# A first stage of 512 tokens, squares on two engines, two state buffers and gate weights in four loads, in a hybrid decoder layer on eight cores

**Profile.** The page is one execution under the profiler, slowest core; times in us unless marked ns, Lnnn a source line. Parts: engine busy times, 40 slices in busy tenths (PEclk is TensorE's granted clock), DMA queues, the critical chain, the costliest instruction groups (busy, mean ns, idle before and its releaser), DMA issues.

```text
span 1152.2 us, 28942 instructions; the slowest of 8 cores (1138.3 to 1152.2 us)
## 1 busy us (share of the span) xinstructions
PE 1039.1 (90%) x8864; PEld 559.9 (49%) x8864; DVE 757.0 (66%) x1379; ACT 733.1 (64%) x1567; POOL 470.0 (41%) x742
## 2 busy tenths in 40 slices
PE   0579999999999999899995999989899899999996
PEld 0445455555555556455552555555354354444442
DVE  0354778888987888797984988977753233233235
ACT  2473768788887879688775877887562434334333
POOL 2123245556543656537453574656533211111110
PEclk9889999999999999899997999989899999999998
DMA  9965434205230244245305423242834451321124
GB/s 191 224 165 95 81 62 75 57 18 84 52 64 20 43 93 87 43 102 106 96 12 95 105 51 96 44 116 95 223 126 169 143 155 35 134 74 48 63 74 147
DMA packets 58940, 108.30 MB, mean 94 GB/s; under 512 B 12876, under 2 KB 39116, under 8 KB 54888
## 3 DMA queue, kind: packets, MB, share of 16 engines
q0 software_dynamic: 9280, 42.26, 20.3%
q1 hardware_dynamic: 48792, 62.01, 17.3%
q10 hardware_dynamic: 720, 2.18, 0.8%
HBM read 114.17 MB, written 37.08 MB: 131 GB/s over the span
## 4 chain that ended last, share of the span: by engine, by line
PE 73%; DMA 7%; issue 6%; DVE 5%; ACT 4%; SPq 3%; POOL 1%; DVEq 0%; ACTq 0%; POOLq 0%
PE ps_B L1635 15%; PE ps_B L1570 15%; PE ps_B L1790 15%; PE ps_B L1546 5%; PE ps_B L1807 3%; SPq L966 3%; DMA sb_gws<-xsm 3%; PE ps_B L1688 3%; DMA S_p<-sb_arena 2%; PE ps_B L1698 2%; PE ps_B L1695 2%; DMA sb_arena<-gate_weights_bf 1%; ACT L63 1%; PE ps_B L1714 1%; PE ps_B L1721 1%
## 5 line engine op out<-in xcount | busy, mean ns | idle before, releaser
L1570 PE MATMUL ps_B<-sb_hT,sb_wt 128*128 128x512 bf16 x1024 | 263.7, 380 | 2.7 <-DVE sb_arena L2182 1.3
L1635 PE MATMUL ps_B<-sb_hT,sb_arena 128*128 128x512 bf16 x1024 | 265.1, 385 | 0.8 <-ACT sb_arena L1874 0.6
L2151 DVE SCALAR_TENSOR_TENSOR sb_arena<-sb_arena,sb_vecs 128x1024 f32<-128x1024 f32 x144 | 201.2, 1399 | 14.9 <-POOL sb_arena L1303 13.4
L63 ACT ACT_TABLE_LOAD x120 | 154.0, 1283 | 22.0 <-DVE sb_arena L2266 7.8
L1635 PEld LDWEIGHTS ps_B<-sb_hT,sb_arena 128*128 128x128 bf16 x1024 | 90.0, 98 | 84.0 <-issue 8.3
L2011 ACT ACTIVATE sb_arena<-ps_B 128x256 bf16<-128x256 f32 x224 | 87.5, 396 | 63.8 <-PE ps_B L1688 62.1
L1570 PEld LDWEIGHTS ps_B<-sb_hT,sb_wt 128*128 128x128 bf16 x1024 | 88.4, 98 | 78.8 <-issue 6.8
L1225 POOL TENSOR_TENSOR sb_hT<-sb_arena 128x512 bf16<-128x512 f32 x24 | 30.4, 1267 | 173.0 <-DVE sb_arena L2256 173.0
L1790 PE MATMUL ps_B<-sb_hT,sb_arena 128*128 128x512 bf16 x384 | 91.9, 383 | 0.8 <-issue 0.8
L2221 DVE CAST_PREDICATED sb_arena<-sb_mkb,ps_B 128x256 bf16<-128x256 uint16 x160 | 68.7, 432 | 36.0 <-PE ps_B L1698 34.9
L2235 DVE SCALAR_TENSOR_TENSOR sb_arena<-sb_arena,sb_egl,ps_B 128x128 bf16<-128x128 f32 x240 | 74.6, 340 | 25.1 <-PE ps_B L1721 24.6
(11 more groups left out here) (294 smaller groups left out, 2176.4 us busy)
## 6 DMA issues: line engine op xcount, KB each, us to landing
sb_arena<-xp SPq DMA_DIRECT2D x26, 512.0 KB, 5.3
sb_arena<-w_bra POOLq DMA_DIRECT2D x32, 256.0 KB, 5.2
sb_wt<-w_head POOLq DMA_DIRECT2D x8, 1024.0 KB, 11.0
S_s<-sb_arena SPq DMA_DIRECT2D x8, 1024.0 KB, 5.6
y_p<-sb_arena SPq DMA_DIRECT2D x16, 512.0 KB, 2.9
sb_arena<-ada_w POOLq DMA_DIRECT2D x5, 1024.0 KB, 26.2
za_scratch<-sb_arena SPq DMA_DIRECT2D x32, 128.0 KB, 3.0
gate_weights_bf<-w_gate POOLq DMA_DIRECT2D x8, 512.0 KB, 7.9
```

What stands on the lines that cost most here:

```text
L63: self.act.preload_act_table_set(self.SETS[name])
L1570: ins = pe.matmul(out=bank(kind, u, "pa", j, nb)[:, :], lhsT=wt[:, k, j * 128:(j + 1) * 128], rhs=hT[:, k, t0:t0 + 512], start=(k == 0), s ...
L1635: ins = pe.matmul(out=bank(kind, v, f"pa{j}", nb)[:, :], lhsT=wA[:, j, k, :], rhs=hT[:, k, t0:t0 + 512], start=(k == 0), stop=(k == 7))
L2151: d_c[j].up(dve.scalar_tensor_tensor(out=acc, in0=pres[j][:, t:t + HW], scalar=vecs[:, V_CB + t * 24 + ch:V_CB + t * 24 + ch + 1], in1=acc ...
```

**Starting point.**

| what | before |
|---|---|
| median of 3 runs | 1155.44 us (1154.6 to 1208.25) |
| profiled execution, its own time | 1153.7 us |
| its span, slowest core (core 3) | 1152.2 us |
| spans of cores 0 to 7 | 1149.5, 1140.7, 1143.0, 1152.2, 1138.3, 1148.1, 1141.7, 1148.5 us |
| VectorE's wait for the store of `S`, cores 0 to 7 | 8.4, 4.9, 6.2, 14.3, 6.3, 9.2, 5.3, 9.1 us |
| TensorE's wait for gate weights, cores 0 to 7 | 3.7, none, 1.4, 3.5, 1.9, 4.6, 2.9, 6.2 us |
| busy on core 3: PE, DVE, ACT, POOL | 90%, 66%, 64%, 41% |
| PE busy on core 3, 80 to 830 us | 700.18 of 750 us |
| PE busy on core 3, 900 to 1153 us | 238.60 of 253 us |
| first 80 us of core 3 | 16.19 MB by DMA, mean 202 GB/s |

**Computes.**

```python
D_MODEL, SEQ, N_HEADS, HEAD_K, HEAD_V, CHUNK = 1024, 2048, 8, 128, 128, 64
def mixer_layer(x, c, buf_a, buf_b, s0, ...):
    shift, scale, gate = jnp.split(jax.nn.silu(c) @ ada_w + ada_b, 3, axis=-1)
    h = rmsnorm(x, norm_pre) * (1.0 + scale[:, None]) + shift[:, None]
    hA, cA, bA, zA, qkv, zB, beta_raw, alpha_raw, gA, gB = jnp.split(h @ w_in, offs, axis=-1)
    a_conv, new_buf_a = causal_dwconv(cA * hA, buf_a, conv_a_w)               # width 3
    yA = ((bA * a_conv) * jax.nn.silu(zA)) @ w_out_a
    qkv_c, new_buf_b = causal_dwconv(qkv, buf_b, conv_b_w)                    # width 4
    q, k, v = jnp.split(jax.nn.silu(qkv_c), [D_K, 2 * D_K], axis=-1)
    q, k = l2norm(q), l2norm(k)                                               # per head
    beta = sigmoid(beta_raw); g = -exp(a_log) * softplus(alpha_raw + dt_bias)
    # per head and token: S = exp(g) S; S = S + beta k (v - k^T S); o = q^T S, in chunks
    o, S = gated_delta_chunked(q, k, v, beta, g, s0)
    yB = (rmsnorm(o, onorm_w) * jax.nn.silu(zB)) @ w_out_b
    merged = sigmoid(gA) * yA + sigmoid(gB) * yB
    y = x + gate[:, None] * rmsnorm(merged @ w_o, norm_post)
    return y, new_buf_a, new_buf_b, S
```

**Modification.** The first stage ends with block 0 (row tiles 0 to 3); tiles 4 to 7 go through the list as blocks 2 and 3 did before. Odd tiles get their sum of squares on VectorE (`bn_stats`, `bn_aggr` and two small operations), even ones stay on ScalarE. The x loads from tile 4 on are issued after the third load of `ada_w` has landed, and branch A's fourth weight block after the first head's weights. In the list the first unit of branch A and of the projections does all parts of its first half before the second half. `S` is kept in two buffers, and a store is waited for one head later. The gate weights of the tail come in four loads, and a unit waits for the quarter that it reads.

```diff
--- before.py
+++ after.py
...
         self.steps = steps.split()
+        self.first = (first or steps).split()
         self.n = 0
 
     def at(self, unit, step):
-        return unit * len(self.steps) + self.steps.index(step) + 1
+        return unit * len(self.steps) + (self.steps if unit else self.first).index(step) + 1
 
     def all(self, unit):
...
-    def f_tokens(nb):
-        return [("F", n, "ev") for n in range(16 + 8 * nb, 24 + 8 * nb)]
+    def f_tokens(b):
+        return [("F", n, "ev") for n in range(8 * b, 8 * b + 8)] if b else [("F", 0, "in")]
 
     def projs():
         for u in range(2 * NH):
-            for j in JS:
-                for nb in range(2):
-                    first = f_tokens(nb) if u == 1 else [("F", 0, "lh1")] if u == 2 else [("F", nb, "in")] if u == 0 else []
+            for j, nb in [(j, nb) for j in JS for nb in range(2)] if u else [(j, nb) for nb in range(2) for j in JS]:
+                for _ in range(1):
+                    first = f_tokens(2 * u + nb) if u < 2 else [("F", 0, "lh1")] if u == 2 else []
                     if u == 0:
                         first.append(("F", 0, "wh"))
...
+                parts = ((0, "h", "act"), (1, "c", "dve"), (3, "z", "act"), (2, "b", "dve"))
+                for part, nb in [(x, nb) for x in parts for nb in range(2)] if v else [(x, nb) for nb in range(2) for x in parts[:3]] + [(parts[3], nb) for nb in range(2)]:
+                    for j, ev, eng in (part,):
                         load = []
                         if f and b == 0 and nb == 0:
                             yield st("dma", k(f"w{j}"), 9.0, ("A", v - 1, *{0: ("t0", 0), 1: ("t0", 0), 3: ("m", 0), 2: ("m", 1)}[j]))
                             load = [k(f"w{j}")]
-                        yield st("pe", k(f"pa{j}", nb), 0.9, *load, *(f_tokens(nb) if v == 1 else [("F", nb, "in"), ("F", j, "wA")] if v == 0 else []), reader=k(ev, nb))
+                        yield st("pe", k(f"pa{j}", nb), 0.9, *load, *(f_tokens(2 * v + nb) if v < 2 else []), *([("F", j, "wA")] if v == 0 else []), reader=k(ev, nb))
...
+                    if nb and j == (1 if v else 3):
                         yield st("pool", k("t0"), 1.5, k("c", 1), *([("A", v - 1, "m", 1)] if v else []))
                         yield st("dve", k("t1"), 1.35, k("t0"))
                         yield st("dve", k("t2"), 1.35, k("t1"))
...
     def f_squares():
-        for nb in range(2):
-            yield st("dma", ("F", nb, "in"), 0.5 + 3.2 * nb)
-        for j, us in ((0, 0.5), (1, 2.0), (3, 3.5), (2, 5.0)):
+        yield st("dma", ("F", 0, "in"), 0.5)
+        for j, us in ((0, 0.5), (1, 2.0), (3, 4.0), (2, 12.0)):
             yield st("dma", ("F", j, "wA"), us)
-        yield st("dma", ("F", 0, "wh"), 9.0)
-        for i in range(8, 17):
-            yield st("dma", ("F", i, "x"), 1.0 + 1.6 * (i - 8))
-            yield st("act", ("F", i, "fs"), 1.05, ("F", i, "x"))
-            if i in (11, 16):
-                yield st("act", ("F", i // 16, "rt"), 0.5, ("F", i, "fs"), table="exp")
+        yield st("dma", ("F", 0, "wh"), 10.0)
+        for i in range(4, 17):
+            yield st("dma", ("F", i, "x"), 2.0 * (i - 3) if i < 8 else 10.0 + 1.8 * (i - 8))
+            if i % 2:
+                yield st("dve", ("F", i, "fs"), 2.1, ("F", i, "x"))
+            else:
+                yield st("act", ("F", i, "fs"), 1.25, ("F", i, "x"))
+            if i in (7, 11, 16):
+                yield st("act", ("F", i // 4 - 1 if i < 16 else 2, "rt"), 0.5, ("F", i, "fs"), ("F", i - 1, "fs"), table="exp")
 
     def f_scales():
-        for i in range(8, 17):
-            yield st("pool" if i % 4 == 3 else "dve", ("F", i, "xh"), 0.75, ("F", 0 if i < 12 else 1, "rt"))
+        for i in range(4, 17):
+            yield st("pool" if i % 4 == 3 else "dve", ("F", i, "xh"), 0.75, ("F", min(i // 4, 3) - 1, "rt"))
 
     def f_turns():
-        for n in range(16, 33):
+        for n in range(8, 33):
             b = n // 8
             after = [("F", i, "xh") for i in (range(4 * b, 4 * b + 4) if n < 32 else (16,))]
-            if n >= 19:
+            if n >= 11:
                 after.append(("F", n - 3, "ev"))
             yield st("pe", ("F", n, "turn"), 0.86, *after)
 
     def f_evictions(odd):
-        for n in range(16 + odd, 33, 2):
+        for n in range(8 + odd, 33, 2):
             if n < 32:
...
-        return [t_load("ga", "pool", "lg0", ["gw0"], 8.0, ("conv", 15, "tp"), *silus),
+        return [t_load("ga", "pool", "lg0", ["gw0", "gw1"], 8.0, ("conv", 15, "tp"), *silus),
                 t_load("ga", "pool", "lwa", ["wa0"], 8.0, ("proj", 15, "pb", 3, 1)),
-                t_load("ga", "pool", "lg1", ["gw1"], 8.0, ("T", 0, "lg0"), *silus, *last),
+                t_load("ga", "pool", "lg1", ["gw2", "gw3"], 8.0, ("T", 0, "lg0"), *silus, *last),
...
-                yield st("pe", ("T", u, "0" + x), 0.9, ("T", 0, f"gw{u // 4}"), reader=("T", u, y))
+                yield st("pe", ("T", u, "0" + x), 0.9, ("T", 0, f"gw{u // 2}"), reader=("T", u, y))
...
-            yield st("pool", k("init"), 1.45, *([] if G < 2 else last), *old)
...
-        S = ar.f32(128); Sbs = [ar.bf16(128), ar.bf16(128)]; yb = ar.bf16(128)
+        Sh = [ar.f32(128), ar.f32(128)]; Sbs = [ar.bf16(128), ar.bf16(128)]; yb = ar.bf16(128)
         osq = ar.bf16(GW); ot = ar.f32(GW); rso = ar.f32(GW); xos = [ar.bf16(GW), ar.bf16(GW)]
+        bn = ar.f32(16)
...
+        p_a = count("p_a", " ".join(f"p{j}{nb}" for j in (0, 1, 3, 2) for nb in range(2)), "p00 p10 p30 p01 p11 p31 p20 p21")
+        a_a = count("a_a", "h0 h1 z0 z1", "h0 z0 h1 z1"); d_a = count("d_a", "c0 c1 t1 t2 b0 b1"); g_a = count("g_a", "hl t0 m0 m1")
...
@@ -911,16 +916,29 @@
             eng.wait_ge(a_ev, 4 * b + 4)
             eng.wait_ge(d_ev, 4 * b + 4)
 
-        def square(act, i):
-            rows = 128 if i < 16 else NS
-            act.wait_ge(s_x[i], 16)
-            if i >= 2:
-                act.wait_ge(a_sq, i - 1)
-            act.activation(out=fjunk[i % 2][0:rows, :], in_=fx[i][0:rows, :], func=AF.Square, accum_out=ssx[0:rows, i:i + 1]).then_inc(a_sq, 1)
+        def square(eng, i):
+            rows, n = 128 if i < 16 else NS, i // 2
+            eng.wait_ge(s_x[i], 16)
+            if i % 2:
+                if n:
+                    eng.wait_ge(d_sq.sem, d_sq.at(n - 1, "sum"))
+                for g in range(2):
+                    d_sq.up(eng.bn_stats(out=bn[:, 6 * g:6 * g + 6], in_=fx[i][:, g * 512:(g + 1) * 512]), n, f"s{g}")
+                eng.wait_ge(d_sq.sem, d_sq.at(n, "s1"))
+                d_sq.up(eng.bn_aggr(out=bn[:, 12:14], in_=bn[:, 0:12]), n, "ag")
+                eng.wait_ge(d_sq.sem, d_sq.at(n, "ag"))
+                d_sq.up(eng.scalar_tensor_tensor(out=bn[:, 14:15], in0=bn[:, 12:13], scalar=bn[:, 12:13], in1=bn[:, 13:14], op0=ALU.mult, op1=ALU.add), n, "ms")
+                eng.wait_ge(d_sq.sem, d_sq.at(n, "ms"))
+                d_sq.up(eng.tensor_scalar(out=ssx[:, i:i + 1], in0=bn[:, 14:15], scalar1=float(D), scalar2=None, op0=ALU.mult), n, "sum")
+            else:
+                if n >= 2:
+                    eng.wait_ge(a_sq, n - 1)
+                eng.activation(out=fjunk[n % 2][0:rows, :], in_=fx[i][0:rows, :], func=AF.Square, accum_out=ssx[0:rows, i:i + 1]).then_inc(a_sq, 1)
 
         def root(act, tables, r, i0, i1):
 
-            act.wait_ge(a_sq, i1)
+            act.wait_ge(a_sq, (i1 + 1) // 2)
+            act.wait_ge(d_sq.sem, d_sq.at(i1 // 2 - 1, "sum"))
             act.wait_ge(g_ones, 7)
             tables.need("exp")
             act.activation(out=tmpx[:, i0:i1], in_=ssx[:, i0:i1], func=AF.Ln, bias=epsc[:, 0:1], scale=1.0 / D).then_inc(a_rt, 1)
...
             for i in (0, 2, 4, 6, *range(8, NT)):
+                if i == 4:
+                    sp.wait_ge(s_ada[2], 16)
                 if i == 16:
                     sp.wait_ge(p_ct, 1)
                 sp.dma_start(out=fx[i] if i < 16 else fx[i][0:NS, :], in_=xp[i * 128:(i + 1) * 128, :] if i < 16 else xsm).then_inc(s_x[i], 16)
...
-            for j in (0, 1, 3, 2):
+            for j in (0, 1, 3):
                 g.dma_start(out=wA[:, j], in_=wt3(w_bra[0, j])).then_inc(s_wA[j], 16)
             g.dma_start(out=wts[0][:], in_=wt3(w_head[0])).then_inc(s_w[0], 16)
+            g.dma_start(out=wA[:, 2], in_=wt3(w_bra[0, 2])).then_inc(s_wA[2], 16)
             g.dma_start(out=wab, in_=wt3(w_ab)).then_inc(s_wg, 16)
             g.dma_start(out=maskb[:], in_=maskb_d).then_inc(s_mk, 16)
             g.dma_start(out=sel24[:], in_=sel24_d).then_inc(s_mk, 16)
             g.dma_start(out=mkb[:].rearrange("p t l n -> p (t l n)"), in_=mks_d).then_inc(s_mk, 16)
-            for i in (3, 7):
-                scale_x(g, i, i // 2)
+            scale_x(g, 3, 1)
 
         def first_scalar(act, tables):
             act.dma_start(out=vecs[:], in_=vecs_d).then_inc(s_vecs, 16)
-            for i in (1, 3, 5, 7):
+            for i in (1, 3):
```

(95 more changed lines are left out.)

1 line of the change is left out of this document (removed).

**Forecast.** It took the kernel as DMA-bound up to 80 us, TensorE nearly full in the middle but stopped by the single state buffer, and TensorE-bound to the end. 8 + 11 + 2 = 21 us off 1155.4 gave 1134 us, range 1121 to 1149.

**Effect.** Slower: a run takes 0.74% more time than it did.

The changed kernel took 1162.43 us (median of 8 runs), the kernel before 1155.02 us beside it: ratio 1.0074, 95% interval 1.0058 to 1.009. It is slower by 0.7%, where 1134 us was forecast. In some executions one half of the cores, or all of them, show a lower granted clock and the time is 4% or more longer; a median can have such runs in it, the ratios are without them.

The account below looks back on a forecast made before the run.

Parts of the forecast that it names:

- what the new order loses at random: Up to the end: unsized deduction from time won early, which was otherwise expected to last because TensorE-bound work follows.
- the strongest danger: Merged list, middle: block 1's turns and evictions push back decay factors and first scan, losing over 21 us; near 1160 us.
- Step 1: First stage, up to 80 us: first units start on blocks 0 and 1, winning 8 of TensorE's 12.7 us idle.
- Step 2: Middle: two state buffers remove waits for the store of S; core 3 falls to about core 4's level, 11 us.
- Step 3: Gate weights: quarter loads take most of the 3.5 us wait, 2 us net of the bytes still ahead.
- Time won early lasts: Up to the end: TensorE-bound work follows, so early gains should last, less what the new order loses at random.

**Why the prediction was wrong.**

The kernel was forecast 21 us faster, at 1134 us, and came out at 1162.4 us, 0.7% slower. The forecast added three gains: 8 us in the first stage, 11 us for the second state buffer, 2 us for the gate weights. The step that failed is the first. With the other two parts alone the kernel took 1147.3 us, 0.9924 of the time before; the new first stage turned that into 1.0074. So it cost 17 us where 8 us were to be won.

**The main cause of the outcome: ScalarE's 10 us wait for a store.** VectorE computes rows of gates that the tail needs, and SyncE stores them to DRAM (`gn_scratch`); ScalarE's first silu of the second unit overwrites them, so it waits for that store. In the kernel before the two fitted within 0.6 us, which was luck of its order. The new first stage changed the merged order. The rows were ready at 144.9 us and not at 154.1, but the two copies from DRAM to DRAM ahead of their store still occupied SyncE's queue until 156.2 us, and the store landed at 161.3 us; ScalarE's order, though, came to the silu at 151.2 us and not at 158.6 us. It stood for 10.2 us with the first head's preparation behind it, and TensorE stood 9.4 us. With the rows at another place and the same order on every engine, the first scan (the first state update on TensorE) started 10.9 us earlier and the ratio to the kernel before went from 1.0074 to 1.001. That is 0.64%, 7.4 us of time. What is left of the loss, 0.1% (0.9998 to 1.0023), isn't clear of zero on the slowest core; in the mean of the cores 4 us are left, 1147.5 against 1143.4 us. The forecast had no term for the reuse of a buffer behind a store: it put what the new order loses at random and named the late decay factors as the strongest danger.

**Step 1, "8 us won in the first stage": it failed, in size and in what it was measured by.** The idle time of TensorE (12.7 us in three stretches of 10 us up to 80 us) was real, but the forecast left out the stretch from 50 to 60 us. There TensorE had been busy 9.59 us, and in the changed kernel it is busy 4.00 us. Over the whole first 80 us it is busy 33.2 us instead of 31.3 us, so little was filled, and what was filled was not on the path. Up to 84 us TensorE had done 60 matmuls of 512 columns instead of 49, but 102 transposes instead of 116; up to 150 us it was 279 against 285. These are the lines of the two groups of such matmuls, and of the transposes, for the first 84 us, before (core 3):

```profile
0.00:84.00 84.00, 11.93 (x49) 5.11 (x50) 0.92 0.87 194
...
0.00:84.00 84.00, 0.00 (x0) 0.00 (x0) 0.92 0.87 194
...
0.00:84.00 84.00, 19.40 (x116) 17.12 (x116) 0.92 0.87 194
```

and after (core 1):

```profile
0.00:84.00 84.00, 11.27 (x40) 4.20 (x40) 0.90 0.85 193
...
0.00:84.00 84.00, 6.45 (x20) 2.34 (x20) 0.90 0.85 193
...
0.00:84.00 84.00, 15.93 (x102) 13.87 (x103) 0.90 0.85 193
```

Each line has the stretch, TensorE's busy time and its instructions. Two things stand against the gain. TensorE's order has the first matmuls of the projections ahead of the transposes of block 1, and they had to wait 6.0 us, from 54 to 60 us, until the first head's weights had landed. That wait is there on every core, 5.2 to 7.0 us, and on none of the kernel before; the line for core 1:

```profile
PE ps_B L1592 <- DMA sb_wt<-w_head: 6.0, 1, 6.0
```

And from 40 to 50 us TensorE ran at a granted clock of 0.50, that is 1.2 GHz, and again from 58 to 64 us, behind that wait. The kernel before had 0.86 from 40 to 50 us and its own 0.50 from 48 to 54 us, after it had been busy 1.36 us of 4 us. The Trainium skill, "TensorE: Matmul & The Clock Gate", section "What's actually happening", says that the clock is throttled by default and activity releases it. The trace agrees in the large: 0.50 at times up to 64 us, where TensorE has gaps, and 1.00 from 80 to 150 us, where it is nearly full (busy 67.1 of 70 us). It doesn't order the two kernels from 40 to 50 us, for in the 20 us before the changed kernel was busy 6.52 us and the kernel before only 2.44 us. Part of the "more busy" in the early stretches is the same work at half speed.

More important, the path to the end doesn't go through those matmuls. It goes through the decay factors, which need all tokens, to the first scan. The last transposes of tokens came at 90.5 us and not at 86.7, and VectorE's last step on the factors began at 135.7 us, in the kernel before at 131.8 us. In the changed kernel more convolution steps stand between the steps of the factors, which accounts for 1.4 of these 3.9 us; the rest was not isolated. The late transposes alone don't explain it: with all squares back on ScalarE they came 2 us earlier and the factors no sooner. Without ScalarE's wait the first scan still started 2.2 us later than before (181.9 against 179.7 us). So the first stage by itself won nothing where it counts. The forecast had named the late first scan as the strongest way to the other side, with 1160 us. The direction was right, and so, nearly, the number, but by luck: the late decay factors that it blamed can be worth no more than what is left without the wait, 2.2 us at the first scan or 4 us of the mean time, and the store was not thought of.

**Step 2, "11 us for the second state buffer": right for this part alone, and mostly lost in the whole.** Alone on the kernel before it took the time to 1144.4 us, ratio 0.9902, and the scans from 716.3 to 709.5 us. That the slowest core would fall towards the level of the others held too: the slowest span went from 1152.2 to 1142.9 us, the mean from 1145.2 to 1139.2 us. The other cores also had more to win than was assumed: the forecast gave them 5 to 6 us of waiting for the store, but cores 0, 5 and 7 waited 8.4 to 9.2 us. In the changed kernel the wait for the store is gone as well, but the scans took 714.6 us, so of those 6.8 us only 1.7 are seen (all three are means of the eight cores). With the gate loads in four parts added to the buffers it is 712.9 us. Where in the middle these 3 to 5 us go was not isolated; the merged order differs in each.

**Step 3, "2 us for the gate weights": nothing in the time.** TensorE's wait for them on the slowest core was 3.1 us with four loads and two state buffers (3.5 us before, 7.6 us with the buffers alone, 1.9 us in the changed kernel). In the mean of the cores it was 3.2 us before (core 1, listed above with none, has 1.1 us), 6.2 us with the buffers alone and 2.2 us with the four loads added. But the time with both was 1147.3 us, not below the 1144.4 us of the buffers alone, and the scans were 3.4 us longer.

**"Time won early lasts" was half right.** The part behind the last scan is 248.6 to 250.5 us in eight kernels, and the scans take 709.5 to 717.5 us. So, up to the 8 us by which the scans differ, the end follows the start of the first scan. The forecast applied that to TensorE's work done by 80 us, when the mark that counts is the start of the first scan. Of the 17 us that the first stage cost, 7.4 are the wait for the store by timing (10.9 by the first scan). The rest, ratio 1.001 against 0.9924, is 10 us on the slowest core. In the mean of the cores it is 9 us, each kernel set against the kernel before beside it (4.0 us above and 5.0 us below). The two traces show 5.6 us of that, 2.5 us at the first scan, 1.3 us in the scans and 1.7 us behind them; they come from different chips, on which the kernel before itself differs by 2.4 us. It isn't traced further, so the cause of this part stays open.

**What to carry to other kernels.**

Find the one event that the rest follows at a fixed distance (here the first scan: everything behind it was 959 to 967 us long, in the mean of the cores, in eight kernels) and price a change by what it does to that event, not by the idle time of the busiest engine. Where a buffer is reused behind a store to DRAM, list what stands ahead of that store in its issuing queue, because a reorder that brings the reuse forward by 7 us meets a store that doesn't come forward with it. When a change bundles several parts, time the small, safe ones alone: here the second state buffer by itself gave 1%, and the bundle took it away. And look at every stretch between the ones in which the idle time was counted: the one left out here, from 50 to 60 us, lost 5.6 us.

**What the runs showed of the hardware.**

A copy of 64 KB from DRAM to DRAM in runs of 64 bytes held SyncE's issue queue for 8.52 us in the kernel before (8.5 to 10.7 us over the cores), 16.28 us in the changed one (14.2 to 16.7 us), and 6.09 us where it was issued at 445 us. The Trainium skill, "DMA: Bandwidth & Descriptors", section "Issuing engines are not separate DMA queues", says that the time to initiate a DMA is usually small beside the DMA itself; here it was 16.28 us out of 20.6 us to landing, so for such a copy the measurement decides otherwise. The Trainium skill, "Perfetto Trace Analysis", section "What "DMA-bound" means", reads a solid stretch of DMA slices on the issuing engine as descriptor generation and not data movement. The trace agrees only in part. The 68 KB store behind the copy, in rows of 4 KB, took 0.53 us to issue, which fits. But the 64 KB copy, with its 1024 runs, held the queue for 16.28 us, and the 384 KB copy issued just before it, with 3072 runs of 128 bytes, for 2.68 us. So the number of runs alone doesn't set it here. Nor does the load of the DMA engines tell the cases apart: their busy share during the hold was 1.02 in the changed kernel, 1.00 in the kernel before and 1.00 where the copy was issued at 445 us. What differs is what was under way with the copy: in the changed kernel, which issued it at 139.9 us, a 1 MB load of head weights had gone out at 137.2 us, in the kernel before it went out at 144.7 us, when the hold was ending. That this lengthens the hold is likely, but was not isolated.

The 68 KB store landed 5.0 us after it went out at 156.3 us, and 10.0 us after it went out at 148.2 us, while a 1 MB weight load and a 512 KB copy were under way.

A sum of squares over 128x1024 on VectorE took two statistics steps of together 1.28 us and three small ones of 0.21, 0.22 and 0.15 us; on ScalarE it took 1.04 us, and 0.19 us for the read of the sum.
